# Eight-expert decoder trunk: the order of the first expert weight loads and the buffers they go to

## The chip, the cores and the metric

One core of one Trainium2 chip runs the whole program. The metric is device time in microseconds (us) of one execution, given as the median of several runs; smaller is better.

## What is computed

Two decoder layers run over 256 tokens of 1024 features in float32. Layer 0 is retention followed by a dense SwiGLU; layer 1 is differential attention followed by a SwiGLU over eight experts, of which each token uses two. This case concerns the last part:

```python
logits = (t @ w_router).astype(jnp.float32)
top_vals, top_idx = lax.top_k(logits, TOP_K)
top_w = jax.nn.softmax(top_vals, axis=-1)
gates = jnp.sum(jax.nn.one_hot(top_idx, N_EXPERTS) * top_w[..., None], axis=1)
for e in range(N_EXPERTS):
    out = out + swiglu(t, w_gate[e], w_up[e], w_down[e]) * gates[:, e:e + 1]
```

Each expert has gate and up weights of 1024 x 3584 and down weights of 3584 x 1024, all in float32.

## The kernel before

**Dense part.** The weights of everything up to the router stream through small buffers. For each weight tile ScalarE (ACT) rounds the raw tile to a high part and VectorE (DVE) subtracts that from the raw tile to get a low part; three matrix products of high and low parts make one float32 product on TensorE (PE).

**Expert part.** An expert's 3584 hidden features are cut into seven steps of 512. The experts go in pairs: a "long" expert, whose up to 128 gathered tokens use the three-product form (`long_hidden` and `long_down`), and a "short" expert, whose up to 64 tokens are multiplied with the raw float32 weights (`short_hidden` and `short_down`, whose matmuls have line 2327). The first long expert is expert 0, known when the program is built. Which expert is the first short one is known only when the router's result is ranked: DVE writes `expert_ids` (line 1767) and raises `ranked`.

**Loads.** SyncE's queue (SP) issues every expert load, from line 814. A load is 2 MB: half of a step's gate and up weights ("gu", halves 0 and 1), or a step's down weights. There are seven buffers in turn (`EXPERT_RAW`, line 45): load v goes to buffer v mod 7 (`two_of`, line 663). Numbered from 0, the first loads are

- loads 0 to 3: gu of steps 0 and 1 of the long expert, load 4: its down of step 0;
- loads 5 and 6: gu of step 0 of the short expert;
- loads 7 and 8: gu of step 2 of the long expert, load 9: its down of step 1; loads 10 and 11: gu of step 1 of the short expert, load 12: its down of step 0; then the same six for each later step (`step_blocks`, line 818), so loads 13 and 14 are gu of step 3 of the long expert and load 15 is its down of step 2.

Before each load SP waits, in this order of loads and in program order, until the buffer is free. For loads 0 to 6 `first_free` (line 771) waits for the dense part's last readers of the memory; buffers 5 and 6 lie over the dense part's split buffers and are free after the last dense matmul. Ahead of loads 5 and 6 SP also waits for `ranked` and reads the expert's number (lines 857 and 858). From load 7 on `free` (line 782) waits for whoever read the buffer last: a long expert's block is free when DVE has made the low part of its fourth quarter (`long_split`), a short expert's block when the matmuls of that block are done.

**Splits.** A long block is split in four quarters. ACT (`hi_through`, line 974) and DVE (`lo_through`, line 1351) keep four quarters ahead of TensorE, no more: a quarter's split waits for the matmuls of the quarter four before it. `block_of` (line 654) says which load a quarter comes from.

**TensorE's order** is written out by hand (`first_steps`, line 2400): gu step 0, gu step 1 with a transpose and a gather in the middle, down step 0, transpose, then `short_hidden("first", 0, 5)` on loads 5 and 6, then a few small matmuls; after that `expert_step` (line 2415) for each step n from 2: gu step n of the long expert, its down of step n-1, gu step n-1 of the short expert, down step n-2 of the short expert. TensorE therefore uses loads 5 and 6 before loads 7 and 8.

Of the kernel before, what the change touches and what calls it, by code (L numbers as in the profile page):

```python
# [28 lines left out]
KC = D // P  # L29
# [89 lines left out]
FIRST_PARTS, FIRST_BLOCKS = 20, 7  # L119
# [389 lines left out]
def stream(nc, ins, out, table):  # L509
# [5 lines left out]
    n_dense = len(dense_sources)  # L515
    first_loop_unit = len(order.unit_done)
# [11 lines left out]
    with ExitStack() as ctx:  # L528
# [43 lines left out]
        sem = {}  # L572
# [81 lines left out]
        def block_of(w, u):  # L654

            if u < first_loop_unit:
                return (u - n_dense) // 4
            if w.units is order.last_units and u >= first_loop_unit + LAST_PARTS - 4:
                return FIRST_BLOCKS + END_DOWN
            step, r = divmod(u - first_loop_unit, STEP_PARTS)  # L660
            return FIRST_BLOCKS + STEP_BLOCKS * step + r // 4

        def two_of(v):
# [66 lines left out]
        short_gu = short_sums[:, :]  # L730
# [30 lines left out]
        def _(sp):  # L761
            w = Count()
# [5 lines left out]
            def long_split(u):  # L768
                sp.wait_ge(sem["lo_ready"], w.at("lo_ready", u + 1))

            def first_free(v):

                if v == 0:
                    sp.wait_ge(sem["pe_done"], w.pe("kvq", 3, 1))
                elif v <= RAW_SLOTS // 2:
                    sp.wait_ge(sem["lo_ready"], n_dense - RAW_SLOTS + 2 * v)
                elif v == RAW_SLOTS // 2 + 1:
                    sp.wait_ge(sem["pe_done"], w.pe("o_turn", 1, 0))
                else:
                    sp.wait_ge(sem["pe_done"], order.unit_done[n_dense - 1])  # L780

            def free(at, j):

                back = j - EXPERT_RAW
                if back < 0 and w.base == 0:
                    v = FIRST_BLOCKS + back
                    if v < 5:
                        long_split(n_dense + 4 * v + 3)
                    else:
                        sp.wait_ge(sem["pe_done"], w.pe("first", "short_gu", 0, v - 5))  # L790
                    return
                if at == "last" and back == END_DOWN:
                    long_split(first_loop_unit + LAST_PARTS - 1)
                    return
                if at == "last" and back > END_DOWN:
                    sp.wait_ge(sem["pe_done"], w.pe(at, "short_gu", STEPS - 2, back - END_DOWN - 1))
                    return
                step, r = divmod(back, STEP_BLOCKS)
                if r < 3:
                    long_split(first_loop_unit + STEP_PARTS * step + 4 * r + 3)  # L800
                    return
                n = step + 2 if step >= 0 else step + 2 + STEPS
                key = (at if step >= 0 else "pair", *(("short_gu", n - 1, r - 3) if r < 5 else ("short_down", n - 2)))
                sp.wait_ge(sem["pe_done"], w.at("pe_done", order.done[key] - (0 if step >= 0 else pe_per_item)))

            def load(v, kind, expert, s, half, new):

                m = e_w[kind[:4]][bass.ds(expert, 1)] if expert is not None else e_w[kind][0:1]
                if new:
                    sp.sem_inc(sem["expert_asked"], 1)  # L810
                src, dst = m[:, s, half] if kind == "gu" else m[:, s], twos[v % EXPERT_RAW]
                if kind == "down_half":
                    src, dst = src[:, :, half * UNIT:(half + 1) * UNIT], dst[:, 0:UNIT]
                sp.dma_start(dst, src.rearrange("o p n -> p (o n)")).then_inc(sem["two_in"][v % EXPERT_RAW], 16)

            FIRST = [("gu", 0, 0, 0), ("gu", 0, 0, 1), ("gu", 0, 1, 0), ("gu", 0, 1, 1), ("down", 0, 0, 0), ("gu", 1, 0, 0), ("gu", 1, 0, 1)]

            def step_blocks(n):

                return [("gu", 0, n, 0), ("gu", 0, n, 1), ("down", 0, n - 1, 0), ("gu", 1, n - 1, 0), ("gu", 1, n - 1, 1), ("down", 1, n - 2, 0)]  # L820
# [6 lines left out]
            def load_blocks(at, j, blocks, now, then, seen):  # L827
                for kind, which, s, half in blocks:
                    block = (kind, which, s < STEPS)
                    free(at, j)  # L830
                    load(FIRST_BLOCKS + j, kind, now[which] if s < STEPS else then[which], s % STEPS, half, block not in seen)
                    seen.add(block)
                    j += 1
                return j

            def experts_of(ahead):
                return [sp.value_load(expert_ids[0:1, bass.ds(w.column(ahead) + which * 3 * EXPERT_PAIRS, 1)], min_val=0, max_val=N_EXPERTS - 1)
                        for which in range(2)]

            def load_pair(base):  # L840
                w.base, j = base, 0
                now, then, seen = experts_of(0), experts_of(1), set()
                for n in range(2, STEPS + 2):
                    j = load_blocks("pair", j, step_blocks(n), now, then, seen)

            for u, (src, kk, n) in enumerate(dense_sources):
                load_dense(u, src, kk, n)
# [3 lines left out]
                        sp.dma_start(x[:, :, cols], x_dram[:, :, cols]).then_inc(sem["x_in"][half], 16)  # L851
                if u == FIRST_UNITS + AHEAD - 1:
                    sp.dma_start(const[:, CONST_FIRST:], table[:, CONST_FIRST:]).then_inc(sem["const_in"], 16)
            for v in range(5):
                first_free(v)
                load(v, FIRST[v][0], None, *FIRST[v][2:], False)
            sp.wait_ge(sem["ranked"], 1)
            short_first = sp.value_load(expert_ids[0:1, 3 * EXPERT_PAIRS:3 * EXPERT_PAIRS + 1], min_val=0, max_val=N_EXPERTS - 1)
            for v in range(5, FIRST_BLOCKS):
                first_free(v)  # L860
                load(v, FIRST[v][0], short_first, *FIRST[v][2:], False)
            load_pair(0)

            sp.wait_ge(sem["routed"], 1)
# [6 lines left out]
            now, seen = experts_of(0), set()  # L871
            for n in range(2, STEPS - 1):
                j = load_blocks("last", j, step_blocks(n), now, None, seen)
# [1036 lines left out]
        def _(pe):  # L1910
            w = Count()
            count = [0, 0]

            def ready(key):
                if order.free[key]:
                    reader, n = order.free[key]
                    pe.wait_ge(sem[reader], w.at(reader, n))
                return bank(key)

            def group(mm, *key):  # L1920
                count[0] += 1
                assert order.done[key] == count[0], key
                mm.then_inc(sem["pe_done"], 1)
# [24 lines left out]
            done = order.unit_done  # L1948
# [88 lines left out]
            for j, (kind, n) in enumerate(RET_ORDER):  # L2037
                pair, stage = divmod(j, 6)
# [54 lines left out]
            for s in range(len(blocks) + 1):  # L2093
                now = s < len(blocks)
                width = blocks[s][1] if now else 0
                n = width * KC // UNIT
# [97 lines left out]
            for i, (hp, t) in enumerate(SOFTMAXES):  # L2194
# [9 lines left out]
                key, n = ("attn_out", hp // 2, t), t + 1  # L2204
# [119 lines left out]
            def short_halves(at_bank, left, right, first, last):  # L2324

                for c in range(2):
                    mm = nc.tensor.matmul(psum[c * SHORT:(c + 1) * SHORT, at_bank, :], left, right[:, c * BLK:(c + 1) * BLK], start=first, stop=last)  # L2327
                return mm

            def block_landed(v):  # L2330
                pe.wait_ge(sem["two_in"][v % EXPERT_RAW], w.block_in(v))
                return two_of(v)

            def short_hidden(at, s, v):
                ready((at, "short_gu", s))
                for half in range(2):
                    right = block_landed(v + half)
                    for kk in range(4):
                        k = 4 * half + kk
                        mm = short_halves(G1, xe_short[:, k, :], right[:, kk, :], k == 0, k == KC - 1)  # L2340
                    group(mm, at, "short_gu", s, half)
# [58 lines left out]
            def first_steps(units):  # L2400

                for half in range(2):
                    pe.wait_ge(sem["long_lo"], half + 1)
                    long_hidden("first", 0, units, range(4 * half, 4 * half + 4))
                long_hidden("first", 1, units, range(4))
                turn_hidden("first", 0)
                short_gather(("short_gather",))
                long_hidden("first", 1, units, range(4, KC))
                long_down("first", 0, units, range(4))
                turn_hidden("first", 1)  # L2410
                pe.wait_ge(sem["short_rows"], 1)
                short_hidden("first", 0, 5)
                slot_sums(("slots",), 0)

            def expert_step(at, n, units):
# [73 lines left out]
            v = FIRST_BLOCKS + END_DOWN + 4  # L2489
# [55 lines left out]
```

## Time and profile before

| | |
|---|---|
| median of 3 runs | 1373.53 us (1372.58 to 1374.31) |
| the profiled execution's own time | 1372.62 us |
| its span, first to last instruction | 1370.8 us |
| TensorE busy | 1327.7 us, 97% of the span |
| VectorE / ScalarE / GpSimd busy | 57% / 48% / 3% |
| moved by DMA | 451.63 MB, mean 329 GB/s |
| granted TensorE clock, mean | 0.992 |

Times in the rows below are microseconds from the span's start. "DMA share" is the mean busy share of the core's 16 DMA engines in a stretch; rounding can put it slightly over 1. A load's time to landing runs from its issue on SP's queue to the event that its data are there, so it holds the time that it stands behind earlier loads. Busy times of TensorE are those of pipelined matmuls and overlap a little.

### The profile page before, as it was taken

Reading aid. Unit: us, or ns where it says so; the run is one execution under the profiler, and the core shown is the slowest. Engines: PE = TensorE matmul, PEld = TensorE weight load, DVE = VectorE, ACT = ScalarE, POOL = GpSimd, SP = SyncE. Lnnn points to the kernel's source line nnn. Section 1 sums busy time; section 2 is a strip of 40 time slices with the busy share of each in tenths; the row PEclk is TensorE's granted clock in tenths of the full one; section 3 lists DMA queues with packets and bytes.
Section 4 is the critical chain, followed back from the end, with each engine's and each line's share of the span. In section 5 each row is a group of like instructions: output and inputs, shape, how many; then the busy total and the mean of one; then the engine's idle time right before and its main releaser. Section 6 shows DMA issues by size and latency. Waiting matters only on the chain.

```text
span 1370.8 us, 16922 instructions
## 1 busy us (share of the span) xinstructions
PE 1327.7 (97%) x6365; PEld 947.2 (69%) x6365; DVE 787.6 (57%) x912; ACT 658.8 (48%) x823; POOL 41.1 (3%) x45
## 2 busy tenths in 40 slices
PE   9999999999999999999999999899998999989997
PEld 8888788888888878755666556566555666646562
DVE  6556355555569757855565466464445565545561
ACT  5444445443464756554554455454445455444451
POOL 1000001000000010100000000000000000000000
PEclk9999999999999999999999999999999999999999
DMA  9745545555456437999999999999999999999994
GB/s 385 297 158 177 183 170 184 184 185 184 157 187 226 168 121 304 390 423 426 411 427 428 429 426 427 413 427 428 426 427 427 414 427 426 427 428 428 427 427 170
DMA packets 40448, 451.63 MB, mean 329 GB/s; under 512 B 4873, under 2 KB 5001, under 8 KB 8368
## 3 DMA queue, kind: packets, MB, share of 16 engines
q1 hardware_dynamic: 37408, 440.82, 79.0%
q0 software_dynamic: 2816, 9.63, 1.8%
q8 instruction: 52, 0.85, 0.3%
q14 instruction: 28, 0.23, 0.0%
q10 hardware_dynamic: 144, 0.09, 0.0%
HBM read 445.52 MB, written 6.55 MB: 330 GB/s over the span
## 4 chain that ended last, share of the span: by engine, by line
PE 79%; DMA 15%; DVE 3%; ACT 1%; issue 1%; POOL 0%; SPq 0%; DVEq 0%; ACTq 0%
PE psum L1939 18%; PE psum L1941 18%; PE psum L1940 18%; PE psum L2327 16%; DMA raw<-in_moe_w_gu 8%; DMA raw_more<-in_moe_w_gu 7%; PE psum L1985 1%; PE psum L1987 1%; PE psum L1986 1%; PE psum L1995 1%; DVE w_lo L1356 1%; ACT w_hi L993 1%; PE psum L2365 1%; PE psum L2358 1%; PE psum L2017 1%
## 5 line engine op out<-in xcount | busy, mean ns | idle before, releaser
L1356 DVE TENSOR_TENSOR w_lo<-raw,w_hi 128x1024 fp32r<-128x1024 f32 (+1 forms) x152 | 267.3, 1771 | 214.4 <-ACT w_hi L993 213.4
L993 ACT CAST w_hi<-raw 128x1024 fp32r<-128x1024 f32 (+1 forms) x152 | 225.3, 1492 | 226.2 <-PE psum L1941 150.2
L1941 PE MATMUL psum<-w_hi,actA_lo 128*128 128x512 f32 (+1 forms) x752 | 292.2, 389 | 0.0
L1939 PE MATMUL psum<-w_hi,actA_hi 128*128 128x512 f32 (+1 forms) x644 | 258.1, 401 | 25.2 <-DVE w_lo L1356 24.0
L1940 PE MATMUL psum<-w_lo,actA_hi 128*128 128x512 f32 (+1 forms) x644 | 250.0, 388 | 0.0
L1939 PEld LDWEIGHTS psum<-w_hi,actA_hi 128*128 128x128 f32 x644 | 122.2, 190 | 70.2 <-DVE w_lo L1356 35.8
L1941 PEld LDWEIGHTS psum<-w_hi,actA_lo 128*128 128x128 f32 x752 | 142.7, 190 | 30.1
L1356 DVE TENSOR_TENSOR w_lo<-raw_more,w_hi 128x1024 fp32r<-128x1024 f32 x76 | 91.2, 1223 | 102.1 <-ACT w_hi L993 101.8
L1940 PEld LDWEIGHTS psum<-w_lo,actA_hi 128*128 128x128 f32 x644 | 122.7, 190 | 22.0
L2327 PE MATMUL psum<-raw,const 128*64 128x512 f32 x608 | 134.7, 595 | 0.0
L993 ACT CAST w_hi<-raw_more 128x1024 fp32r<-128x1024 f32 x76 | 78.2, 1050 | 107.0 <-DMA raw_more<-in_moe_w_gu 70.6
L2327 PE MATMUL psum<-raw_more,const 128*64 128x512 f32 x544 | 121.0, 595 | 2.3 <-DMA raw_more<-in_moe_w_down 1.4
L1939 PE MATMUL psum<-w_hi,actB_hi 128*128 128x512 f32 x292 | 114.9, 394 | 0.0
L1940 PE MATMUL psum<-w_lo,actB_hi 128*128 128x512 f32 x292 | 114.1, 391 | 0.0
L2327 PEld LDWEIGHTS psum<-raw,const 128*64 128x64 f32 x608 | 42.4, 137 | 81.9 <-issue 81.9
L2327 PEld LDWEIGHTS psum<-raw_more,const 128*64 128x64 f32 x544 | 37.9, 137 | 75.2 <-issue 74.0
L1941 PE MATMUL psum<-w_hi,actB_lo 128*128 128x512 f32 x184 | 71.8, 390 | 0.0
L1732 DVE TENSOR_TENSOR actA_lo<-psum,actB_hi 128x512 fp32r<-128x512 f32 x27 | 18.6, 690 | 87.7 <-ACT actB_hi L1244 87.7
L1941 PE MATMUL psum<-w_hi_fourth,actA_lo 128*128 128x512 f32 x168 | 66.4, 395 | 0.0
L1244 ACT CAST actB_hi<-psum 128x512 fp32r<-128x512 f32 x27 | 15.8, 586 | 104.4 <-PE psum L2365 104.4
L1941 PE MATMUL psum<-w_third,actA_lo 128*128 128x512 f32 x168 | 65.5, 390 | 0.0
L1939 PEld LDWEIGHTS psum<-w_hi,actB_hi 128*128 128x128 f32 x292 | 54.9, 188 | 11.8 <-issue 0.2
(272 smaller groups left out, 1883.7 us busy)
## 6 DMA issues: line engine op xcount, KB each, us to landing
raw<-in_moe_w_gu SPq DMA_DIRECT2D x49, 2048.0 KB, 24.7
raw_more<-in_moe_w_gu SPq DMA_DIRECT2D x47, 2048.0 KB, 26.0
raw_more<-in_moe_w_down SPq DMA_DIRECT2D x24, 2048.0 KB, 26.2
raw<-in_moe_w_down SPq DMA_DIRECT2D x23, 2048.0 KB, 26.0
work<-in_moe_w_gu SPq DMA_DIRECT2D x16, 2048.0 KB, 26.2
raw<-in_ret_w_in SPq DMA_DIRECT2D x22, 1024.0 KB, 10.1
work<-in_moe_w_down SPq DMA_DIRECT2D x8, 2048.0 KB, 24.5
raw<-in_ffn_w_gate SPq DMA_DIRECT2D x11, 1024.0 KB, 4.8
```

What stands on the lines that cost most here:

```text
L993: nc.scalar.copy(hi_of(u)[:, 0:size], raw_of(w, u)[:, 0:size]).then_inc(sem["hi_ready"], 1)
L1244: nc.scalar.copy(eT_last[0] if at == "last" and n == STEPS - 1 else eT_hi, bank((at, "long_turn", n))).then_inc(sem["long_turn_hi"], 1)
L1356: nc.vector.tensor_tensor(lo_of(u)[:, 0:size], raw_of(w, u)[:, 0:size], as_f32(hi_of(u)[:, 0:size]), ALU.subtract).then_inc(sem["lo_ready" ...
L1732: nc.vector.tensor_tensor(lo, bank((at, "long_turn", n)), as_f32(hi), ALU.subtract).then_inc(sem["long_turn_lo"], 1)
L1939: nc.tensor.matmul(dst, l_hi[:, k, cols], r_hi[:, kk, rcols], start=first, stop=False)
L1940: nc.tensor.matmul(dst, l_hi[:, k, cols], r_lo[:, kk, rcols], start=False, stop=False)
L1941: return nc.tensor.matmul(dst, l_lo[:, k, cols], r_hi[:, kk, rcols], start=False, stop=last)
L1985: nc.tensor.matmul(dst, w_h[:, kk, cols], x_h[:, k, :], start=k == m == 0, stop=False)
L1986: nc.tensor.matmul(dst, w_h[:, kk, cols], x_l[:, k, :], start=False, stop=False)
L1987: mm = nc.tensor.matmul(dst, w_l[:, kk, cols], x_h[:, k, :], start=False, stop=k == KC - 1 and m == 1)
L1995: mm = nc.tensor.transpose(dst[:, m * P:(m + 1) * P], src[:, m * P:(m + 1) * P], c_("ident"))
L2327: mm = nc.tensor.matmul(psum[c * SHORT:(c + 1) * SHORT, at_bank, :], left, right[:, c * BLK:(c + 1) * BLK], start=first, stop=last)
```

## The change

Loads 5 and 6 become the gu of step 2 of the long expert, which needs no router result; they keep buffers 5 and 6 and the wait of `first_free`, and stand ahead of the wait for `ranked`. The gu of step 0 of the short expert become loads 7 and 8, in buffers 0 and 1, each after the split of the block that was there. From load 9 on the loads and their buffers are the same. `block_of` and `short_hidden` are told of the new places, and `free` of the new waits: load 12 (buffer 5) and load 13 (buffer 6) now wait for the splits of the two step 2 blocks, load 14 (buffer 0) and load 15 (buffer 1) for the first short expert's matmuls. The order of work on TensorE, ACT and DVE is unchanged.

```diff
--- before.py
+++ after.py
@@ -658,6 +658,8 @@
             if w.units is order.last_units and u >= first_loop_unit + LAST_PARTS - 4:
                 return FIRST_BLOCKS + END_DOWN
             step, r = divmod(u - first_loop_unit, STEP_PARTS)
+            if w.base == 0 and step == 0 and r < KC:
+                return FIRST_BLOCKS - 2 + r // 4
             return FIRST_BLOCKS + STEP_BLOCKS * step + r // 4
 
         def two_of(v):
@@ -782,12 +784,15 @@
             def free(at, j):
 
                 back = j - EXPERT_RAW
-                if back < 0 and w.base == 0:
-                    v = FIRST_BLOCKS + back
-                    if v < 5:
-                        long_split(n_dense + 4 * v + 3)
-                    else:
-                        sp.wait_ge(sem["pe_done"], w.pe("first", "short_gu", 0, v - 5))
+                v = FIRST_BLOCKS + back
+                if w.base == 0 and v < 5:
+                    long_split(n_dense + 4 * v + 3)
+                    return
+                if w.base == 0 and v < FIRST_BLOCKS:
+                    long_split(first_loop_unit + 4 * (v - 5) + 3)
+                    return
+                if w.base == 0 and v < FIRST_BLOCKS + 2:
+                    sp.wait_ge(sem["pe_done"], w.pe("first", "short_gu", 0, v - FIRST_BLOCKS))
                     return
                 if at == "last" and back == END_DOWN:
                     long_split(first_loop_unit + LAST_PARTS - 1)
@@ -813,7 +818,7 @@
                     src, dst = src[:, :, half * UNIT:(half + 1) * UNIT], dst[:, 0:UNIT]
                 sp.dma_start(dst, src.rearrange("o p n -> p (o n)")).then_inc(sem["two_in"][v % EXPERT_RAW], 16)
 
-            FIRST = [("gu", 0, 0, 0), ("gu", 0, 0, 1), ("gu", 0, 1, 0), ("gu", 0, 1, 1), ("down", 0, 0, 0), ("gu", 1, 0, 0), ("gu", 1, 0, 1)]
+            FIRST = [("gu", 0, 0, 0), ("gu", 0, 0, 1), ("gu", 0, 1, 0), ("gu", 0, 1, 1), ("down", 0, 0, 0), ("gu", 0, 2, 0), ("gu", 0, 2, 1)]
 
             def step_blocks(n):
 
@@ -841,7 +846,8 @@
                 w.base, j = base, 0
                 now, then, seen = experts_of(0), experts_of(1), set()
                 for n in range(2, STEPS + 2):
-                    j = load_blocks("pair", j, step_blocks(n), now, then, seen)
+                    done = 2 if base == 0 and n == 2 else 0
+                    j = load_blocks("pair", j + done, step_blocks(n)[done:], now, then, seen)
 
             for u, (src, kk, n) in enumerate(dense_sources):
                 load_dense(u, src, kk, n)
@@ -851,14 +857,14 @@
                         sp.dma_start(x[:, :, cols], x_dram[:, :, cols]).then_inc(sem["x_in"][half], 16)
                 if u == FIRST_UNITS + AHEAD - 1:
                     sp.dma_start(const[:, CONST_FIRST:], table[:, CONST_FIRST:]).then_inc(sem["const_in"], 16)
-            for v in range(5):
+            for v in range(FIRST_BLOCKS):
                 first_free(v)
                 load(v, FIRST[v][0], None, *FIRST[v][2:], False)
             sp.wait_ge(sem["ranked"], 1)
             short_first = sp.value_load(expert_ids[0:1, 3 * EXPERT_PAIRS:3 * EXPERT_PAIRS + 1], min_val=0, max_val=N_EXPERTS - 1)
-            for v in range(5, FIRST_BLOCKS):
-                first_free(v)
-                load(v, FIRST[v][0], short_first, *FIRST[v][2:], False)
+            for half in range(2):
+                long_split(n_dense + 4 * half + 3)
+                load(FIRST_BLOCKS + half, "gu", short_first, 0, half, False)
             load_pair(0)
 
             sp.wait_ge(sem["routed"], 1)
@@ -2409,7 +2415,7 @@
                 long_down("first", 0, units, range(4))
                 turn_hidden("first", 1)
                 pe.wait_ge(sem["short_rows"], 1)
-                short_hidden("first", 0, 5)
+                short_hidden("first", 0, FIRST_BLOCKS)
                 slot_sums(("slots",), 0)
 
             def expert_step(at, n, units):
```

## Rows read from the trace of the kernel before

**Rows 1.** Busy time by stretch: width, engines' busy us, granted clock, DMA share, GB/s.

```profile
515.00:523.00 8.00, 7.58 (x43) 6.41 (x43) 6.38 (x28) 4.68 (x8) 0.69 (x1) 0.81 0.00 0
523.00:555.00 32.00, 31.11 (x163) 26.10 (x163) 24.86 (x27) 21.02 (x23) 7.59 (x4) 1.00 0.95 396
591.00:838.00 247.00, 247.00 (x1136) 158.12 (x1133) 142.61 (x156) 125.47 (x145) 4.10 (x4) 1.00 1.01 425
838.00:1330.00 492.00, 466.48 (x2117) 295.15 (x2115) 265.28 (x271) 233.61 (x275) 9.65 (x9) 0.99 1.01 425
```

**Rows 2.** ACT's waits for DMA, 556 to 838 us: total, times, longest.

```profile
ACT w_hi L993 <- DMA raw_more<-in_moe_w_gu: 11.6, 3, 5.6
```

**Rows 3.** The same waits, 838 to 1330 us.

```profile
ACT w_hi L993 <- DMA raw<-in_moe_w_gu: 59.7, 8, 11.2
ACT w_hi L993 <- DMA raw_more<-in_moe_w_gu: 59.0, 11, 14.2
ACT w_hi L993 <- DMA work<-in_moe_w_gu: 27.8, 5, 9.8
```

**Rows 4.** The chain that ended last: two step marks of TensorE, the last DMA wait.

```profile
583.72 10.45 PE psum L2327 x48
...
611.80 10.45 PE psum L2327 x48
...
1277.34 27.20 DMA raw<-in_moe_w_gu
```

**Rows 5.** SP's issues in order of time: loads 4 to 7, 9, 11 to 15.

```profile
503.14 0.43 SPq L814 DMA_DIRECT2D work<-in_moe_w_down  x1
522.73 0.88 SPq L814 DMA_DIRECT2D raw_more<-in_moe_w_gu  x2
529.25 0.34 SPq L814 DMA_DIRECT2D raw_more<-in_moe_w_gu  x1
...
541.44 0.33 SPq L814 DMA_DIRECT2D raw<-in_moe_w_down  x1
...
556.09 0.33 SPq L814 DMA_DIRECT2D work<-in_moe_w_gu  x1
562.48 0.33 SPq L814 DMA_DIRECT2D raw_more<-in_moe_w_down  x1
565.84 3.33 SPq L814 DMA_DIRECT2D raw_more<-in_moe_w_gu  x2
574.38 0.33 SPq L814 DMA_DIRECT2D raw<-in_moe_w_down  x1
```

**Rows 6.** SP's wait for the ranked expert numbers: total, times, longest.

```profile
SPq L858 <- DVE expert_ids L1767: 18.2, 1, 18.2
```

**Rows 7.** Instructions that free buffers: start, us, engine, line.

```profile
514.10 0.39 PE L1941 MATMUL psum<-w_hi,actA_lo 128*128 128x512 f32 x1
...
527.78 1.22 DVE L1356 TENSOR_TENSOR w_lo_fourth<-raw_more,w_hi_fourth 128x1024 fp32r<-128x1024 f32 x1
...
554.71 1.21 DVE L1356 TENSOR_TENSOR w_lo_fourth<-work,w_hi_fourth 128x1024 fp32r<-128x1024 f32 x1
...
558.58 7.09 PE L2327 MATMUL psum<-raw_more,const 128*64 128x512 f32 x32
...
567.46 1.22 DVE L1356 TENSOR_TENSOR w_lo_fourth<-raw_more,w_hi_fourth 128x1024 fp32r<-128x1024 f32 x1
...
572.99 1.23 DVE L1356 TENSOR_TENSOR w_lo_fourth<-raw,w_hi_fourth 128x1024 fp32r<-128x1024 f32 x1 [0.17 <-ACT w_hi_fourth L993]
```

**Rows 8.** One load, issue to landing (last number, us): loads 5, 3, 13, 15.

```profile
raw_more<-in_moe_w_gu SPq DMA_DIRECT2D x1, 2048.0 KB, 7.6
raw<-in_moe_w_gu SPq DMA_DIRECT2D x1, 2048.0 KB, 8.1
raw_more<-in_moe_w_gu SPq DMA_DIRECT2D x1, 2048.0 KB, 10.0
raw<-in_moe_w_down SPq DMA_DIRECT2D x1, 2048.0 KB, 11.2
```

## The prediction

> **What bounds the kernel now.** I first read the busy times by stretch. From 591 to 838 us TensorE has no idle time and the DMA engines are full too; from 838 to 1330 us the DMA engines are still full, at the same 425 GB/s, and TensorE is idle for 492.00 - 466.48 = 25.5 us [rows 1]. The reader is to see two full resources that change places as the one that sets the pace. The waits say the same: before 838 us ACT waits 11.6 us for expert loads, after it 59.7 + 59.0 + 27.8 = 146.5 us [rows 2, 3].
>
> The rates explain the turn. While TensorE sets the pace a step takes 611.80 - 583.72 = 28.08 us [rows 4] and uses six loads, 4.68 us for each. The loads come more slowly: load 13 lands at 565.84 + 10.0 = 575.84 us, and load 15, issued at 574.38 us, 11.2 us later at 585.58 us [rows 5, 8], which is 9.74 us for two, 4.87 us each; I use 4.9 us. The loads lag by about 6 x 4.9 - 28.08 = 1.3 us more in each step, until the lead that they had is gone. From there on the end is set by the DMA engines: the last wait for a load on the chain is for one that is issued at 1277.34 us and takes 27.2 us to land [rows 4], five to six loads deep in a queue that never runs dry. So a microsecond in which the DMA engines stand idle at the start of the expert part is a microsecond at the end, and one that is filled is one gained, as long as it is filled for good.
>
> There is such a hole: from 515 to 523 us nothing is moved [rows 1]. SP has issued load 4 at 503.14 us and issues loads 5 and 6 only at 522.73 us [rows 5], after 18.2 us in the wait for the ranked expert numbers [rows 6].
>
> **The change, part by part.** *The wait for the ranking is moved behind loads 5 and 6.* They still wait for the last dense matmul, which ends at 514.10 + 0.39 = 514.49 us [rows 7]. Issue moves from 522.73 to about 514.6 us: 8.1 us earlier. No load is added or removed, and none of the work on TensorE, ACT or DVE moves. The wait that is passed holds up only the short expert's two loads and what follows on SP, and these now wait for something later anyway (next).
>
> *Loads 7 and 8, now the short expert's, go to buffers 0 and 1.* Load 7 was issued at 529.25 us [rows 5], just after the last quarter of the block in buffer 0 was split, at 527.78 + 1.22 = 529.00 us [rows 7]. That wait is the same one as before, so the issue stays at 529.25 us. This holds for loads 7 to 11: load 9 goes out at 541.44 us and load 11 at 556.09 us, the latter right after the split that ends at 554.71 + 1.21 = 555.92 us [rows 5, 7]. These splits follow TensorE, not the loads. All seven buffers are full by then, so two loads that come 8.1 us earlier open gaps behind them instead of pulling the others forward. By load 11 nothing of the 8.1 us is left: before, load 11 already went out to a queue that had run empty for a moment (the DMA share from 523 to 555 us is 0.95 [rows 1]), so load 11 lands when it did.
>
> The short expert's loads land near 529.25 + 7.6 = 536.9 us and 4.9 us after that; TensorE reads them from 558.58 us on [rows 7]. Nothing waits there.
>
> *The buffers are freed in another order.* This is what costs. TensorE uses the short expert's blocks at 558.58 to 565.67 us, and only then the step 2 blocks [rows 7]. Before, SP's waits came in that order: load 12 at 562.48 us and load 13 at 565.84 us behind the short expert's matmuls, load 14 at 565.84 + 3.33 - 0.33 = 568.84 us and load 15 at 574.38 us behind the splits of the step 2 blocks, which end at 567.46 + 1.22 = 568.68 and 572.99 + 1.23 = 574.22 us [rows 5, 7]. After, loads 12 and 13 wait for these splits, so they go out at 568.84 and 574.38 us; loads 14 and 15 wait for matmuls that have long ended, but stand behind load 13 in SP's program order. Buffers 0 and 1 are empty and nobody fills them for some 12 and 9 us.
>
> How long an unqueued load takes to land lies between 7.6 us (load 5) and 8.1 us (load 3) [rows 8]; I take the middle, 7.85 us. Load 12 lands at 568.84 + 7.85 = 576.7 us. Load 13 lands at the later of 576.7 + 4.9 = 581.6 and 574.38 + 7.85 = 582.2 us; before it was 575.84 us. That is 6.4 us later, with ends 6.1 and 6.6 us. Loads 14 and 15 follow 4.9 us apart, and load 16 and those after it have free buffers before the queue gets to them, so the 6.4 us is never lost or won back.
>
> The Trainium skill gives another price for a lone load: "DMA: Bandwidth & Descriptors", section "Anatomy of one DMA", fits 2.0 us plus bytes at 436 GB/s on GpSimd's path, 6.8 us for 2 MB. By that figure load 13 would land at 574.38 + 6.8 = 581.2 us and the loss would be 5.3 us; the rows at 7.6 and 8.1 us are for these very loads on SP's queue and decide.
>
> A check by gaps: from load 5's issue at 514.6 us the queue would stand empty for 4.9 us before load 7, 2.4 before load 9, 4.9 before load 11, 7.9 before load 12 and 0.6 before load 13, in all 20.7 us. Before, from load 5's landing at 522.73 + 7.6 = 530.33 us to load 13's at 575.84 us, 45.5 us passed for eight loads of 4.9 us, which leaves 6.3 us. The balance is 20.7 - 6.3 - 8.1 = 6.3 us lost.
>
> *Does TensorE feel it at once?* No: the step 3 blocks (loads 13 and 14) are wanted near 594 us, behind the short expert's matmuls that begin at 583.72 us and last 10.45 us [rows 4], and they land at 582.2 and 587.1 us. The lead shrinks by 6.4 us, so the loads overtake TensorE 6.4 / 1.3, about five steps, earlier, near 700 instead of 838 us, and the end moves by the full 6.4 us.
>
> **The sum.** The profiled execution took 1372.62 us, so 1379.0 us on its own scale; the median of the three runs is 0.9 us above it, and I forecast the median: 1373.5 + 6.4 = 1379.9 us.
>
> **The rivals.** *Faster: the filled hole counts in full.* If the loads after the sixth were held up by the queue and not by buffers, the 8.1 us would carry to the end: 1373.5 - 8.1 = 1365.4 us. For it speaks the empty stretch and the full DMA engines after 838 us [rows 1]. The Trainium skill ("Trainium Kernel Development and Optimization", section "Best Practices") advises overlapping DMA with compute, and by that rule the hole should be filled; the trace agrees that there is a hole, and the rows on the buffers say that it cannot be kept filled. It decides at load 13: it would need an issue before 568 us, against a split that ends at 574.22 us [rows 7]. Chance 0.06.
>
> *No change: the delay is hidden.* TensorE has no idle time until 838 us [rows 1]; if the queue had spare time later, it would catch up, for 1373.5 us. Against it: the DMA share is 1.01 throughout, before and after 838 us [rows 1], so there is nothing to catch up with. The same time comes if the change does not do what it says and the loads go out when they did. Chance 0.08.
>
> *Slower, but by another amount*, as when the last wait falls on a load from which more or less work is left, or the splits of step 2 run a little earlier with their data long there: 2.9 to 8.5 us, inside the slower side.
>
> **How the numbers follow.** A run of this kernel can be told from no change by about 0.2%, 2.75 us. Slower by more than that gets 0.86, no change 0.08, faster 0.06. My own sum with its bounds and the spread of the runs (0.9 us either way) gives 1378.7 to 1381.0 us; to take in most of the last rival I widen it to 1376.8 to 1382.0 us.
>
> **What would show it right or wrong.** In the changed profile loads 5 and 6 go out near 514.6 us, load 7 still at 529.25, load 11 at 556.1, load 12 near 568.8 and loads 13 to 15 together from 574.4 us. The DMA share drops between 557 and 575 us. The first waits of ACT for loads come earlier than 838 us and their sum grows by about 6 us. I am wrong if load 13 goes out clearly before 574 us, or if it does not and the end fails to move.

## The result and the profile after

The changed kernel takes 1380.1 us (median of 5 runs, 1378.14 to 1381.33) against 1373.53 us before (1372.58 to 1375.51): a ratio of 1.0049 with a 95% interval of 1.0038 to 1.0060, 6.6 us slower. The forecast was 1379.9 us.

First the busy times by stretch of the kernel after; columns as in [rows 1]. The line that stands by itself is a stretch of the kernel before that was not shown there.

```profile
515.00:523.00 8.00, 7.57 (x52) 6.27 (x52) 5.72 (x28) 4.68 (x8) 0.70 (x1) 1.00 0.87 325
523.00:555.00 32.00, 31.11 (x164) 26.03 (x163) 26.23 (x29) 21.02 (x23) 7.60 (x4) 1.00 0.85 323
555.00:576.00 21.00, 21.00 (x100) 13.68 (x99) 18.23 (x51) 11.55 (x13) 0.00 (x0) 1.00 0.71 254
591.00:838.00 247.00, 242.50 (x1115) 154.28 (x1112) 139.11 (x154) 124.00 (x145) 4.11 (x4) 1.00 1.01 425
838.00:1330.00 492.00, 464.59 (x2107) 293.29 (x2106) 262.35 (x270) 230.75 (x273) 9.65 (x9) 0.99 1.01 425
```

```profile
555.00:576.00 21.00, 21.00 (x101) 13.65 (x100) 18.39 (x50) 11.38 (x13) 0.00 (x0) 1.00 1.00 389
```

The hole is filled: the DMA share from 515 to 523 us went from 0.00 [rows 1] to 0.87. Behind it two other holes opened: 0.85 instead of 0.95 from 523 to 555 us, and 0.71 instead of 1.00 from 555 to 576 us, the last alone 0.29 x 21 = 6 us of empty queue. TensorE's work up to 576 us goes on as it did. The price shows only later: TensorE is now idle for 4.5 us before 838 us, where it had no idle time, and for 492.00 - 464.59 = 27.4 us after it instead of 25.5. Together that is 6.4 us more.

Why the queue stood empty is on SP. These are its issues after: loads 5 and 6, 7, 9, 11, 12, 13 and 14, 15.

```profile
515.79 1.43 SPq L819 DMA_DIRECT2D raw_more<-in_moe_w_gu  x2
528.87 0.35 SPq L819 DMA_DIRECT2D raw_more<-in_moe_w_gu  x1
...
541.13 0.34 SPq L819 DMA_DIRECT2D raw<-in_moe_w_down  x1
...
555.76 0.33 SPq L819 DMA_DIRECT2D work<-in_moe_w_gu  x1
568.58 0.33 SPq L819 DMA_DIRECT2D raw_more<-in_moe_w_down  x1
574.13 0.85 SPq L819 DMA_DIRECT2D raw_more<-in_moe_w_gu  x2
575.16 0.33 SPq L819 DMA_DIRECT2D raw<-in_moe_w_down  x1
```

Against [rows 5]: loads 5 and 6 go out about 7 us earlier, loads 7, 9 and 11 within 0.4 us of their old times, loads 12 and 13 go out 6.1 and 8.3 us later, and loads 13, 14 and 15 leave within 1.03 us. For 12.8 us, from 555.76 to 568.58 us, SP issues nothing. The time to landing of loads 13, 14 and 15:

```profile
raw_more<-in_moe_w_gu SPq DMA_DIRECT2D x1, 2048.0 KB, 8.2
...
raw_more<-in_moe_w_gu SPq DMA_DIRECT2D x1, 2048.0 KB, 12.6
...
raw<-in_moe_w_down SPq DMA_DIRECT2D x1, 2048.0 KB, 17.4
```

Load 13 lands at 574.13 + 8.2 = 582.3 us (575.84 before), load 14 at 574.65 + 12.6 = 587.3, load 15 at 575.16 + 17.4 = 592.6 us (585.58 before).

And the waits for loads that stand on the chain that ended last (the work followed back from the last instruction, at each step to what it had waited for): the first and the last of the kernel after, then the first of the kernel before. The numbers are the issue of the load and its time to landing.

```profile
764.75 28.42 DMA raw_more<-in_moe_w_gu
...
1283.71 27.41 DMA raw<-in_moe_w_gu
```

```profile
849.30 29.92 DMA raw<-in_moe_w_gu
```

The first one lands at 764.75 + 28.42 = 793.2 us instead of 879.2 us: the loads overtake TensorE 86 us earlier. The last is the one of [rows 4], issued 6.4 us later.

### The profile page after: what moved, and what is told of

It is laid out like the page before. It is cut to its first block, busy times and chain, and to the rows that moved or that the text cites. A ratio compares the mean times of both kernels' runs of the same rounds, so it can differ in the third digit from the quotient of the medians.

```text
span 1377.4 us, 16918 instructions
## 1 busy us (share of the span) xinstructions
PE 1328.6 (96%) x6365; PEld 947.0 (69%) x6365; DVE 785.7 (57%) x912; ACT 657.5 (48%) x823; POOL 41.2 (3%) x45
## 4 chain that ended last, share of the span: by engine, by line
PE 75%; DMA 20%; DVE 3%; ACT 1%; issue 1%; POOL 0%; SPq 0%; DVEq 0%; ACTq 0%
PE psum L1945 17%; PE psum L1947 17%; PE psum L1946 17%; PE psum L2333 14%; DMA raw_more<-in_moe_w_gu 9%; DMA raw<-in_moe_w_gu 8%; DMA work<-in_moe_w_gu 2%; PE psum L1993 1%; PE psum L1991 1%; PE psum L1992 1%; DVE w_lo L1362 1%; PE psum L2001 1%; ACT w_hi L999 1%; PE psum L2371 1%; PE psum L2364 1%
## 5 line engine op out<-in xcount | busy, mean ns | idle before, releaser
L1947 PEld LDWEIGHTS psum<-w_hi,actA_lo 128*128 128x128 f32 x752 | 142.3, 189 | 30.1
L2333 PE MATMUL psum<-raw,const 128*64 128x512 f32 x624 | 138.3, 594 | 0.0
L2333 PE MATMUL psum<-raw_more,const 128*64 128x512 f32 x528 | 117.6, 595 | 2.3 <-DMA raw_more<-in_moe_w_down 1.4
## 6 DMA issues: line engine op xcount, KB each, us to landing
raw<-in_moe_w_gu SPq DMA_DIRECT2D x49, 2048.0 KB, 27.4
```

The lines of the kernel that those rows point to most:

```text
L1947: return nc.tensor.matmul(dst, l_lo[:, k, cols], r_hi[:, kk, rcols], start=False, stop=last)
```

## The experiments

All ratios are to the kernel before on the same chip. Numbers of loads are those of the list in the description of the kernel. Only waits and the order of issue on SP differ; every kernel does the whole computation. In the profiled executions of e2, e4, e5, e6 and e7 the issue of load 11 lies 1.3 to 1.7 us earlier than in the kernel before, and so do the later times; the last section comes back to this.

**e1: the hole put back, the rest of the change kept.** The loop over the first loads is cut in two, and loads 5 and 6 stand behind the wait for the ranking again.

```diff
-            for v in range(FIRST_BLOCKS):
+            for v in range(5):
...
             sp.wait_ge(sem["ranked"], 1)
             short_first = sp.value_load(...)
+            for v in range(5, FIRST_BLOCKS):
+                first_free(v)
+                load(v, FIRST[v][0], None, *FIRST[v][2:], False)
```

> The changed kernel, but loads 5 and 6 (step 2 of the long expert) wait for the ranking again, so they go out near 522.7 us instead of 515.8 us; all else stays. My theory: the early issue is worth nothing, because loads 7 to 13 wait for buffers; load 13 still lands near 582 us and the time stays that of the change, 1380 us (1379 to 1381). Rival (the filled hole is worth its 7 to 8 us, and the other order of freeing costs some 14 us): 1387 to 1388 us. Rival (the early loads themselves do the harm): back to 1373.5 us.

Measured: 1379.17 us (1378.59 to 1381.3), ratio 1.0039 (1.0025 to 1.0053); the kernel of the change has 1.0049 (1.0038 to 1.0060). The issues of loads 5 to 7 (three in one row), 11, 12 and 13, 14:

```profile
524.09 5.38 SPq L819 DMA_DIRECT2D raw_more<-in_moe_w_gu  x3
...
556.04 0.33 SPq L819 DMA_DIRECT2D work<-in_moe_w_gu  x1
568.87 0.33 SPq L819 DMA_DIRECT2D raw_more<-in_moe_w_down  x1
574.42 0.85 SPq L819 DMA_DIRECT2D raw_more<-in_moe_w_gu  x2
```

Load 5 is back at 524.09 us, and from load 11 on the issues are within 0.3 us of those of the change. So the 8 us of early issue are worth nothing that can be measured. The rival that saw a gain of 7 to 8 us hidden under a larger loss is out, and so is the one that blamed the early loads.

**e2: SP issues loads 14 and 15 ahead of 12 and 13.** Loads, buffers and waits are those of the change.

```diff
-                for n in range(2, STEPS + 2):
-                    done = 2 if base == 0 and n == 2 else 0
-                    j = load_blocks("pair", j + done, step_blocks(n)[done:], now, then, seen)
+                if base == 0:
+                    both = step_blocks(2) + step_blocks(3)
+                    for j in (2, 3, 4, 7, 8, 5, 6, 9, 10, 11):
+                        load_blocks("pair", j, both[j:j + 1], now, then, seen)
+                    j = 12
+                for n in range(2 if base else 4, STEPS + 2):
+                    j = load_blocks("pair", j, step_blocks(n), now, then, seen)
```

> The changed kernel, but SP issues loads 14 and 15 ahead of loads 12 and 13, in the order in which their buffers come free; loads, buffers and waits stay. My theory: issues near 562.5, 565.8, 568.7 and 574.3 us as in the kernel before, the sixteenth load lands near 591 us again, and the time is that of the kernel before, 1373.5 us (1372.5 to 1375). Rival (the hole that is filled counts once the order is mended): about 8 us under the kernel before, 1365.4 us. Rival (the loss sits in the buffers or in the early loads and not in SP's order): 1380 us.

Measured: 1372.86 us (1371.69 to 1373.67, 10 runs), ratio 0.9995 (0.9985 to 1.0005). Its issues of loads 14, 15, 12 and 13, and its DMA share:

```profile
561.23 0.33 SPq L819 DMA_DIRECT2D raw_more<-in_moe_w_gu  x1
564.59 0.33 SPq L819 DMA_DIRECT2D raw<-in_moe_w_down  x1
567.65 0.33 SPq L819 DMA_DIRECT2D raw_more<-in_moe_w_down  x1
573.12 0.33 SPq L819 DMA_DIRECT2D raw_more<-in_moe_w_gu  x1
```

```profile
515.00:523.00 8.00, 7.57 (x56) 6.40 (x56) 6.51 (x28) 5.26 (x9) 0.69 (x1) 1.00 0.91 346
523.00:555.00 32.00, 31.11 (x160) 25.87 (x159) 26.16 (x31) 20.44 (x22) 7.59 (x4) 1.00 0.86 322
555.00:576.00 21.00, 21.00 (x100) 13.66 (x99) 18.32 (x48) 12.34 (x14) 0.00 (x0) 1.00 1.00 397
```

The order of four issues undoes the whole loss, with the loads in the changed places and the hole filled (0.91). Between 555 and 576 us the share is 1.00 again. The filled hole brings nothing here either: what it moves early is missing from 523 to 555 us (0.86, against 0.95 before).

**e3: the two waits alone, in the kernel before.**

```diff
                     else:
                         sp.wait_ge(sem["pe_done"], w.pe("first", "short_gu", 0, v - 5))
+                        long_split(first_loop_unit + 4 * (v - 5) + 3)
                     return
```

> The kernel before, with two waits added and nothing moved: load 12 also waits for the split of the first half of step 2, load 13 for that of the second half. My theory: these two waits alone make the whole loss; load 12 goes out near 568.7 us, load 13 near 574.3 us, and the time is that of the change, 1380 us (1379 to 1381). Rival (moved loads and buffers make the loss, the waits are covered by TensorE's lead over the loads): 1373.5 us.

Measured: 1380.85 us (1379.0 to 1381.64), ratio 1.0049 (1.0032 to 1.0066), the ratio of the change itself. Loads 12, 13 and 14:

```profile
568.94 0.33 SPq L815 DMA_DIRECT2D raw_more<-in_moe_w_down  x1
574.47 0.85 SPq L815 DMA_DIRECT2D raw_more<-in_moe_w_gu  x2
```

The loss needs no moved load and no other buffer: two later waits on SP make all of it.

**e4: more of the same.** In the change, loads 12 and 13 wait longer still.

```diff
-                    long_split(first_loop_unit + 4 * (v - 5) + 3)
+                    long_split(first_loop_unit + 11)
                     return
```

> The changed kernel, but loads 12 and 13 both wait until the down block of step 1 is split, near 580.3 us. Load 12 then lands near 588.2 us and load 13 near 593.1 us instead of 582.0 us, 11 us later. My theory (a microsecond of empty queue here is a microsecond at the end): 1380.1 + 11 = 1391 us (1389.5 to 1392.5). Rival (part of such a delay is taken up by the lead that the loads still have over TensorE): at most half of it, under 1386 us.

Measured: 1389.84 us (1389.15 to 1390.97), ratio 1.0120 (1.0103 to 1.0137).

The issues of load 12 and of loads 13 and 14, and load 13's time to landing:

```profile
579.27 0.33 SPq L819 DMA_DIRECT2D raw_more<-in_moe_w_down  x1
579.87 0.85 SPq L819 DMA_DIRECT2D raw_more<-in_moe_w_gu  x2
...
raw_more<-in_moe_w_gu SPq DMA_DIRECT2D x1, 2048.0 KB, 12.9
```

Load 13 lands at 579.87 + 12.9 = 592.77 us, 10.4 us after the change's 582.33. The time grows by 9.7 us (medians; by the ratios 1.0120 - 1.0049, about 9.8 us). The lead takes up little of it, if anything.

**e5 and e6: one wait at a time, in the kernel before.** Ahead of the `return` of e3's place stands one line more, with 5 for load 12 in e5 and with 6 for load 13 in e6.

```diff
+                    if v == 5:
+                        long_split(first_loop_unit + 4 * (v - 5) + 3)
                     return
```

> The kernel before, with one wait added: load 12 also waits for the split of the first half of step 2 (near 568.7 us instead of 562.5 us); load 13 keeps its own wait and goes out behind it. My theory (the queue stands empty until SP's first late wait ends, and later waits only count if they end later still): load 12 lands near 576.9, load 13 near 581.8, load 14 near 586.7 us instead of 580.6 us, so 6 us are lost, nearly the whole of what both waits cost: 1379.5 us (1378.5 to 1380.5). Rival (the two waits add up, each with about its share): near 1376.7 us.

> The kernel before, with one wait added: load 13 also waits for the split of the second half of step 2 (near 574.3 us instead of 565.8 us); load 12 goes out at 562.5 us as before. My theory: load 13 lands near 582.2 us instead of 575.8 us, and loads 14 and 15 behind it, 6.4 us are lost: 1380 us (1379 to 1381). Rival (the two waits add up): near 1376.7 us.

Measured: load 12 alone 1378.2 us (1377.5 to 1379.02), ratio 1.0032 (1.0019 to 1.0044); load 13 alone 1379.25 us (1377.66 to 1381.41), ratio 1.0046 (1.0029 to 1.0063). Loads 12, then 13 and 14, of e5, and the same of e6:

```profile
567.17 0.33 SPq L816 DMA_DIRECT2D raw_more<-in_moe_w_down  x1
567.69 0.85 SPq L816 DMA_DIRECT2D raw_more<-in_moe_w_gu  x2
```

```profile
560.84 0.33 SPq L816 DMA_DIRECT2D raw_more<-in_moe_w_down  x1
572.79 0.85 SPq L816 DMA_DIRECT2D raw_more<-in_moe_w_gu  x2
```

The two do not add up: 4.5 and 5.6 us by the medians, 10.1 us together, against 7.2 us for both in e3. Load 13's wait alone makes most of the loss, and e6's interval takes in the 1.0049 of both. For e5 the median is just below what I expected (1378.5 to 1380.5 us), nearer to it than to the rival's 1376.7 us; but that is a ratio of 1.0022, which lies inside e5's interval. It is e6, whose interval begins at 1.0029, that speaks against the rival, and by a small margin.

**e7: loads 5 and 6 later still, in the kernel before.**

```diff
+            long_split(n_dense + 3)
             for v in range(5, FIRST_BLOCKS):
                 first_free(v)
```

> The kernel before, with loads 5 and 6 held until buffer 0 is split, so that they go out near 529.2 us instead of 522.7 us, 6.5 us later; nothing else changes. My theory: loads 5 to 12 have slack, because loads 9, 11 and 12 find the queue empty or nearly so; what the queue has of it is its 6.3 us of gaps up to load 13, less the 2 to 4 us that other transfers and slower stretches take of them, so 2 to 4 us are lost at most: 1375 to 1377.5 us, 1376 us taken. Rival (a microsecond of empty queue anywhere before load 13 is a microsecond at the end): 1380 us.

Measured: 1375.48 us (1374.3 to 1378.4, 10 runs), ratio 1.0018 (1.0009 to 1.0028), 2.5 us by the ratio and 1.8 by the medians. Loads 5 and 6, and the busy times:

```profile
527.91 0.88 SPq L814 DMA_DIRECT2D raw_more<-in_moe_w_gu  x2
```

```profile
523.00:555.00 32.00, 31.11 (x159) 25.90 (x159) 26.18 (x31) 20.43 (x22) 7.59 (x4) 1.00 0.83 340
555.00:576.00 21.00, 21.00 (x100) 13.65 (x99) 18.30 (x48) 12.40 (x14) 0.00 (x0) 1.00 1.01 426
```

Loads 5 and 6 had a few microseconds of slack. Five more microseconds of empty queue (0.83 instead of 0.95 from 523 to 555 us) cost about half of that: the queue makes up the rest between 555 and 576 us, where it moves 426 GB/s against 389 in the kernel before. So the rival by which any empty microsecond costs one at the end (1380 us, a ratio of 1.0046) is wrong for this stretch. Ahead of load 11 an empty queue costs nothing that can be measured (e1, e2) or about half of itself (e7); from load 12 on it is paid nearly in full (e3, e4).

## Why the prediction was right, and where it was off

**The hole is worth nothing: shown.** The prediction said that loads 7 to 11 wait for splits that follow TensorE. They went out at their old times, and e1 and e2 show it from both sides: with and without the hole the time is the same within the noise, for either order of issue. By e2's interval at most 2 us of the 8 could be hidden in it (1.0 - 0.9985 of 1373.7 us).

**The order of freeing costs 6.4 us: shown.** Load 12 was forecast at 568.84 us and went out at 568.58, load 13 at 574.38 and went out at 574.13; the landing of load 13 was forecast at 582.2 us and came at 582.3. e3 makes the same loss with the two waits alone, and e2 takes it away with the order alone. The stalled item is SP's program: load 14's buffer came free after the short expert's matmuls, near 562 us, and its issue stood behind load 13's wait until 574.65 us. The Trainium skill says in "DMA: Bandwidth & Descriptors", section "Anatomy of one DMA", that a wait on a semaphore happens on the issuing sequencer, ahead of dispatch, and not in the DMA engines; the trace agrees, with a free buffer left unfilled for some 12 us.

**A lone load takes 7.85 us: right.** The load that goes out to an empty queue is load 12:

```profile
raw_more<-in_moe_w_down SPq DMA_DIRECT2D x1, 2048.0 KB, 7.9
```

It lands at 568.58 + 7.9 = 576.5 us. Load 13, for which I took the same 7.85 us, is issued before that and took 8.2 us; it went out 0.25 us earlier than forecast, so that the two differences nearly cancel. The Trainium skill's fit in "DMA: Bandwidth & Descriptors", section "Anatomy of one DMA", gives an estimate of 6.8 us for 2 MB on GpSimd's path; load 12 on SP's queue took 7.9 us, and the measured value decides.

**The end moves by the full amount: shown.** 6.6 us of medians for 6.5 us of later landing (582.3 against 575.84), and in e4 9.7 us more for a landing 10.4 us later. Within single executions it is plainer still. Issue and time to landing of load 16, in the kernel before, after the change and in e4:

```profile
580.68 0.33 SPq L814 DMA_DIRECT2D raw<-in_moe_w_gu  x1
raw<-in_moe_w_gu SPq DMA_DIRECT2D x1, 2048.0 KB, 10.0
...
580.35 0.33 SPq L819 DMA_DIRECT2D raw<-in_moe_w_gu  x1
raw<-in_moe_w_gu SPq DMA_DIRECT2D x1, 2048.0 KB, 17.1
...
581.66 0.33 SPq L819 DMA_DIRECT2D raw<-in_moe_w_gu  x1
raw<-in_moe_w_gu SPq DMA_DIRECT2D x1, 2048.0 KB, 25.8
```

It lands at 590.68, 597.45 and 607.46 us, and the spans are 1370.8, 1377.4 and 1387.3 us: from that landing to the end it is 780.1, 780.0 and 779.8 us. In all nine profiled executions, with spans from 1370.2 (e2) to 1387.3 us, it is 779.8 to 781.1 us. What an experiment does to the time has thus happened, to within about a microsecond, by the time load 16 is there.

That the forecast of 1379.9 us met the median to 0.2 us is in part luck: the interval of the ratio leaves a loss of 5.2 to 8.2 us.

**Off: when TensorE feels it.** The step that the lead shrinks by 1.3 us in each step of the expert was mis-sized. I forecast the turn about five steps earlier, near 700 instead of 838 us. On the chain it came at 793 instead of 879 us, 86 us earlier, which is three steps of 28.08 us [rows 4]. Where the loads set the pace, the next landing on the chain is that of the load 12 places, or two steps, further on:

```profile
823.94 29.39 DMA work<-in_moe_w_gu
```

That is (823.94 + 29.39 - 793.17) / 2 = 30.1 us a step, not 6 x 4.9 = 29.4. The 42 loads from load 13 (582.3 us) to the first landing on the chain (793.17 us) come at the same 30.1 us a step. So the lead shrinks by 2.0 us a step, and 6.5 / 2.0 is about three steps. My 4.87 us for a load came from two loads alone; these 42 took 5.02 us each, and why they took longer stays open. The end does not depend on this number.

**Off: what an idle microsecond costs.** I wrote that a microsecond in which the DMA engines stand idle at the start of the expert part is one at the end. e3 and e4 bear that out from load 12 on; in e7 loads 5 and 6 went out 5.2 us later, and 1.8 to 2.5 us of that reached the end. The sum does not need the general sentence, since the 6.4 us are taken at load 13.

**Off: the sum of ACT's waits.** I wrote that it would grow by about 6 us. The waits of ACT for gate and up loads from 556 to 838 us and from 838 to 1330 us are now:

```profile
ACT w_hi L999 <- DMA raw_more<-in_moe_w_gu: 27.9, 5, 9.3
ACT w_hi L999 <- DMA raw<-in_moe_w_gu: 15.4, 3, 7.1
ACT w_hi L999 <- DMA work<-in_moe_w_gu: 1.3, 1, 1.3
```

```profile
ACT w_hi L999 <- DMA raw<-in_moe_w_gu: 61.9, 9, 9.2
ACT w_hi L999 <- DMA raw_more<-in_moe_w_gu: 60.2, 11, 14.2
ACT w_hi L999 <- DMA work<-in_moe_w_gu: 30.9, 6, 9.7
```

These are 44.6 us instead of 11.6 [rows 2] and 153.0 instead of 146.5 [rows 3], 39.5 us more in all. What counts is TensorE's idle time, and that grew by 6.4 us. ACT works four quarters ahead of TensorE, so most of its waits must pass while TensorE still has work; that reason is argued from the program and no run tests it.

## What to carry to other kernels

In this kernel an empty stretch of the queue was not worth filling, because the buffers behind it came free no earlier. With a fixed ring of buffers, follow the next loads to what each one waits for, and look for the first one that waits for data and not for a buffer. When a load is moved to another buffer, compare the order in which buffers come free with the order in which the queue asks for them; one late wait holds back every load behind it, free buffers or not. Here the loss could be foretold from the ends of the two instructions that the moved waits wait for and the time that a lone load takes to land.

## What the runs showed of the hardware that was not expected

In the profiled execution of the kernel before the granted TensorE clock was 0.50 from 520 to 522.5 us, the lower level of 1.2 GHz, and the 32 gather matmuls of line 2284 took 5.39 us. After the change the same matmuls took 3.81 us at a granted clock of 1.00:

```profile
520.00 5.39 PE L2284 MATMUL psum<-work 128*128 128x128 f32 x32
```

```profile
521.27 3.81 PE L2290 MATMUL psum<-work 128*128 128x128 f32 x32
```

Ahead of them TensorE ran the same small matmuls, with one gap of 0.4 us, in both. Of the nine profiled executions, those of the kernel before and of e3 show the lower level (5.39 and 5.44 us), the other seven 3.81 us, with the DMA engines busy (e2) or idle (e1, e5) at the time. So neither the change nor idle DMA engines alone explain it, and what does stays open. It moves such a trace's times by 1.6 us from there on, which is why the changed kernel's issues at 528.87 us and later are 0.3 us early although the execution was 1.3 us late at its last dense matmul.
